# First block of a two-block transformer kernel: another deal of the row-block sums, two weight splits moved ahead of the second modulation, the mixer's modulation chunks moved by one place, and the output product done in split parts

### What does this kernel compute?

```python
mod = (jax.nn.silu(c) @ w_ada[i] + b_ada[i]).reshape(B, N_ADA, D)[:, :, None, :]   # six vectors of 1024
h = _rmsnorm(x, norm1_w[i]) * (1.0 + mod[:, 1]) + mod[:, 0]                        # hc: the same for ctx
gq, gk, gv, gz, gg, rq, rk, rv, rg = jnp.split(h @ w_in, IN_SPLIT_POINTS, axis=-1) # w_in: 1024 x 3616
# rq and rk are rotated (rope); gated linear attention and retention, both ways, give o_g and o_r
o_g = _head_rmsnorm(o_gf + _flip(o_gb), gla_norm_w) * jax.nn.silu(gg)
o_r = _head_layernorm(o_rf + _flip(o_rb), ret_norm_w) * jax.nn.silu(rg)
out = jnp.concatenate([o_g, o_r], axis=-1) @ w_out                                 # 256x1024 @ 1024x1024
x = x + mod[:, 2] * x_out
h2 = _rmsnorm(x, norm2_w[i]) * (1.0 + mod[:, 4]) + mod[:, 3]
x = x + mod[:, 5] * _expert_choice_ffn(h2, w_router[i], ...)                       # 16 experts, 17 MB each
```

### What does the change do?

Five edits, all in the first block.

1. ACT's `w1_high(2)`, `w1_high(3)` and DVE's `w1_low(2)`, `w1_low(3)` (the weights of step 1) move ahead of the copy and the addition of the fourth modulation chunk.
2. The 64 pieces are dealt to nine steps instead of eight, `x_columns(3)` goes from step 4 to 5 and `x_columns(7)` from step 8 to 9; the last `modulation` of this stage goes from step 9 to 10. The rotated copies of `rope` no longer lie in the buffer of `srg` but in two of the sum buffers, so that GpSimd waits for `x_columns(6)`, and ACT no longer waits for `rope` before step 12.
3. In the mixer PE does chunk 9 after the scores, 10 and 11 one place later, and 12 after the first head of retention.
4. The output product is split: ACT makes high parts of `w_out` (`out1_high`) and of the mixed heads (`mix_high`), DVE the low parts (`out1_low`, `mix_low`), and `project_half` uses `split_product`. `mix1_ready` now counts the eight low parts, and SP waits for all of them.
5. SP issues expert load 2 after load 0 instead of before.

```diff
-        UNITS1 = 28
+        UNITS1, UNITS_OUT1 = 28, KT
...
-            return srg[:, 2 * (n % 2):2 * (n % 2) + 2, :]
+            return view(b1_end + 512 + 512 * (n % 2), 2, T)
...
-        X_PIECES = (12, 10, 10, 10, 10, 4, 4, 4)
-        X_COLS_AT = {2: (0,), 3: (1,), 4: (2, 3), 5: (4,), 6: (5,), 7: (6,), 8: (7,)}
+        X_PIECES = (10, 8, 8, 8, 10, 5, 5, 6, 4)
+        X_COLS_AT = {2: (0,), 3: (1,), 4: (2,), 5: (3, 4), 6: (5,), 7: (6,), 9: (7,)}
...
-            sp.wait_ge(S("mix1_ready"), 2)
+            sp.wait_ge(S("mix1_ready"), 8)
             ada_load(ADA_LATE)
             ada_load(ADA_LATE + 1)
...
             expert_load(1)
-            expert_load(2)
             sp.wait_ge(S("tile_in"), PROJ1_END[-1] + 4)
             expert_load(0)
             sp.wait_ge(S("tile_in"), PROJ1_END[-1] + KT)
-            for n in (3, 6, 7):
+            for n in (2, 3, 6, 7):
                 expert_load(n)
...
-            pool.wait_ge(S("x_acc"), 8 * XADA)
+            pool.wait_ge(S("ada_cols"), ADA_FIRST + XADA - 1)
...
             def project_half(mt, half):
 
-                src = (mix_g, mix_r)[half]
+                pe.wait_ge(S("w_lo_ready"), UNITS1 + mt + 1 + LEAD)
                 for k in range(4):
-                    c_ = mt % 4 * P
-                    m = mm(out1_bank(mt), slot(W_OUT1_SLOT[mt // 4], KT, 512)[:, 4 * half + k, c_:c_ + P], src[:, k, :],
-                           half == 0 and k == 0, half == 1 and k == 3)
+                    if mt == 0:
+                        pe.wait_ge(S("mix1_ready"), 4 * half + k + 1)
+                    m = split_product(out1_bank(mt), (out1_hi[mt % 4][:, 4 * half + k, :], out1_lo(mt)[:, 4 * half + k, :]),
+                                      (mix_hi[half][:, k, :], mix_lo[half][:, k, :]), half == 0 and k == 0, half == 1 and k == 3)
...
             first_high(0, 1)
+            w1_high(2)
+            w1_high(3)
             ada_out(3)
             first_high(4, 0)
-            w1_high(2)
-            w1_high(3)
...
-                if p == 12:
-                    act.wait_ge(S("rope_out"), 4)
...
             A(rs[:, 0:8], rs[:, 0:8], ACT.Sqrt).then_inc(S("hn_rms"), 1)
-            ada_out(12)
+            ada_out(11)
+            out1_high(0)
+            out1_high(1)
             for hh in range(RH):
                 act.wait_ge(S("or_ps"), hh + 1)
                 A(orr[:, hh, :], PB[6 + hh % 2][:, 0:T], ACT.Copy).then_inc(S("or_out"), 1)
+                if hh == 1:
+                    mix_high(0)
+                if hh == 2:
+                    out1_high(2)
+                    out1_high(3)
...
             first_apply(0, 1)
+            w1_low(2)
+            w1_low(3)
             modulation(4, [(0, 4, 8), (0, 12, 16)], 7)
             scales(0, first=4)
             first_apply(4, 0)
-            w1_low(2)
-            w1_low(3)
...
-                if p == 9:
+                if p == 10:
                     modulation(ADA_FIRST + XADA, [(0, 16, 48)], 7)
...
             def head_mix(g, banks):
                 o_, w_, dst = ((og, "gnorm", mix_g), (orr, "rnorm", mix_r))[g]
                 for hh in range(4):
-                    i_ = V.scalar_tensor_tensor(dst[:, hh, :], o_[:, hh, :], v0(w_, 4)[:, hh:hh + 1],
-                                                PB[banks[hh // 2]][:, hh % 2 * T:(hh % 2 + 1) * T], ALU.mult, ALU.mult)
-                i_.then_inc(S("mix1_ready"), 1)
+                    V.scalar_tensor_tensor(dst[:, hh, :], o_[:, hh, :], v0(w_, 4)[:, hh:hh + 1],
+                                           PB[banks[hh // 2]][:, hh % 2 * T:(hh % 2 + 1) * T], ALU.mult, ALU.mult) \
+                        .then_inc(S("mix1_raw"), 1)
+                    if g and hh:
+                        mix_low(g, hh - 1)
+                if g:
+                    mix_low(g, 3)
```

More of the change, by code:

```diff
@@ L468, in build, with out1_raw, out1_lo @@
         wgz_hi, wgz_lo = wgz_parts[:, :, 0:32], wgz_parts[:, :, 32:64]
-        UNITS1 = 28
+        UNITS1, UNITS_OUT1 = 28, KT
+        out1_hi = [parts32r(f"out1_hi{n}", at_, KT, P)
+                   for n, at_ in enumerate((b3_end, B1["rktm"][0], B1["rq"][0], B1["sgg"][0]))]
+        assert B1["Sg"][0] <= b3_end and b3_end + KT * P <= B1["Sr"][0]
+        out1_raw_lo = [parts32r(f"out1_lo{n}", n * KT * P, KT, P) for n in range(8)]
+        mix_hi = [parts32r(f"mix{n}_hi", at_, 4, T) for n, at_ in enumerate((B1["gv"][0], B1["gq"][0]))]
+        mix_lo = [parts32r(f"mix{n}_lo", at_, 4, T) for n, at_ in enumerate((B1["gv"][0] + 1024, B1["rv"][0] + 1024))]
+        def out1_raw(mt):
+            return view(W_OUT1_SLOT[mt // 4] * SLOT + mt % 4 * KT * P, KT, P)
+        def out1_lo(mt):
+            return out1_raw_lo[4 * W_OUT1_SLOT[mt // 4] + mt % 4]
         def unit1_raw(u):
@@ L890, in _ @@
             pool.dma_start(resid[:, :, T:N2], ap["ctx2T"]).then_inc(S("second_in"), 16)
-            pool.wait_ge(S("mix1_ready"), 2)
+            pool.wait_ge(S("mix1_ready"), 8)
             at = PERS + names2["cR"][0]
@@ L2020, in _, with out1_high, mix_high @@
             i_.then_inc(S("Sr_out"), 1)
+            def out1_high(mt):
+                if mt % 4 == 0:
+                    act.wait_ge(S(f"slot_full{W_OUT1_SLOT[mt // 4]}"), OUT1_LOADED[mt // 4])
+                if mt == 2:
+                    act.wait_ge(S("rsc_ps"), RH)
+                if mt >= 4:
+                    act.wait_ge(S("tile_in"), PROJ1_END[-1] + mt - 3)
+                A(out1_hi[mt % 4], out1_raw(mt), ACT.Copy).then_inc(S("w_hi_ready"), 1)
+            def mix_high(g):
+                for hh in range(4):
+                    act.wait_ge(S("mix1_raw"), 4 * g + hh + 1)
+                    A(mix_hi[g][:, hh, :], (mix_g, mix_r)[g][:, hh, :], ACT.Copy).then_inc(S("mix1_hi"), 1)
             act.wait_ge(S("hn_step"), 2)
             A(rs[:, 0:8], rs[:, 0:8], ACT.Sqrt).then_inc(S("hn_rms"), 1)
-            ada_out(12)
+            ada_out(11)
+            out1_high(0)
+            out1_high(1)
             for hh in range(RH):
@@ L2653, in _ @@
             scored(2)
+            out1_low(0)
             dve.wait_ge(S("hnorm_ps"), 2)
@@ L2656, in _ @@
             scored(3)
-            dve.wait_ge(S("or_out"), 4)
+            for hh in range(4):
+                mix_low(0, hh)
+            for mt in range(1, 4):
+                out1_low(mt)
+            dve.wait_ge(S("or_out"), 6)
             dve.wait_ge(S("hnorm_ps"), 3)
```

56 lines of the change are left out of this document (32 added, 24 removed).

### What did one profiled run look like?

How to read it: one execution, slowest core, us unless ns; L and a number is a source line. 1 busy time by engine, 2 the same in 40 slices (tenths; PEclk the granted TensorE clock), 3 DMA queues, 4 the chain that set the end, 5 groups by cost and what they waited for, 6 DMA issues and landing times.

```text
span 1726.7 us, 30433 instructions
## 1 busy us (share of the span) xinstructions
PE 1626.2 (94%) x12972; PEld 1252.3 (73%) x12972; DVE 924.1 (54%) x1783; ACT 545.9 (32%) x945; POOL 63.4 (4%) x120
## 2 busy tenths in 40 slices
PE   6999999999999899998989999989999999899998
PEld 4899677565655555555555557959999998599998
DVE  4875644334643121121112126987888887787776
ACT  3243323402301100000000004456555555474443
POOL 0001001000000000000000000000000000000000
PEclk9999999999999999999999999999999999999999
DMA  9975849999999999999999998464445352655430
GB/s 389 354 243 199 352 167 425 403 424 424 425 424 424 424 425 424 424 424 426 425 425 423 425 425 357 171 244 147 176 172 189 146 220 103 263 195 183 166 140 24
DMA packets 66998, 527.64 MB, mean 306 GB/s; under 512 B 6697, under 2 KB 16169, under 8 KB 28864
## 3 DMA queue, kind: packets, MB, share of 16 engines
q1 hardware_dynamic: 52320, 471.18, 67.8%
q0 software_dynamic: 14560, 54.75, 8.0%
HBM read 523.81 MB, written 1.05 MB: 304 GB/s over the span
## 4 chain that ended last, share of the span: by engine, by line
PE 65%; DMA 23%; DVE 9%; ACT 2%; issue 1%; SPq 0%; DVEq 0%; ACTq 0%
PE bank L932 65%; DMA big<-in_w_exp_gate 8%; DMA big<-in_w_exp_down 7%; DMA big<-in_w_exp_up 5%; DVE big L2985 2%; DVE w_lo L2357 2%; DMA big<-in_w_ada 2%; DVE big L2357 1%; DMA big<-in_ada_half 1%; DMA big<-in_ada_w 1%; DVE big L2496 1%; DVE big L3042 1%; ACT w_hi L2176 0%; DVE big L3117 0%; DVE big L3101 0%
## 5 line engine op out<-in xcount | busy, mean ns | idle before, releaser
L932 PE MATMUL bank<-big 128*32 128x352 f32 (+10 forms) x7376 | 944.6, 408 | 82.2 <-DMA big<-in_w_exp_down 27.3
L932 PEld LDWEIGHTS bank<-big 128*32 128x32 f32 (+4 forms) x7376 | 577.1, 143 | 437.5 <-issue 271.6
L2357 DVE TENSOR_TENSOR w_lo<-big,w_hi 128x1024 fp32r<-128x1024 f32 x212 | 257.6, 1222 | 83.0 <-ACT w_hi L2317 53.1
L932 PE MATMUL bank<-h_lo,w_hi 128*128 128x256 f32 (+1 forms) x1040 | 296.3, 285 | 0.0
L932 PE MATMUL bank<-h_hi,w_hi 128*128 128x256 f32 (+1 forms) x896 | 257.3, 287 | 7.0 <-DVE h_lo L2388 3.3
L932 PE MATMUL bank<-h_hi,w_lo 128*128 128x256 f32 (+1 forms) x896 | 255.1, 285 | 0.0
L932 PEld LDWEIGHTS bank<-h_lo,w_hi 128*128 128x128 f32 x1040 | 198.6, 191 | 0.7
L2357 DVE TENSOR_TENSOR big<-big 128x256 f32<-128x256 f32 (+6 forms) x223 | 115.2, 526 | 156.5 <-ACT big L2152 131.5
L932 PEld LDWEIGHTS bank<-h_hi,w_hi 128*128 128x128 f32 x896 | 171.6, 191 | 10.7 <-issue 5.2
L2317 ACT ACTIVATE w_hi<-big 128x1024 fp32r<-128x1024 f32 x120 | 127.0, 1058 | 146.8 <-PE bank L932 146.8
L932 PEld LDWEIGHTS bank<-h_hi,w_lo 128*128 128x128 f32 x896 | 171.8, 192 | 0.7
(11 more groups left out here) (269 smaller groups left out, 1401.9 us busy)
## 6 DMA issues: line engine op xcount, KB each, us to landing
big<-in_w_exp_gate SPq DMA_DIRECT2D x64, 1408.0 KB, 22.1
big<-in_w_exp_up SPq DMA_DIRECT2D x64, 1408.0 KB, 21.2
big<-in_w_exp_down SPq DMA_DIRECT2D x48, 1536.0 KB, 22.1
big<-in_mlp_w SPq DMA_DIRECT2D x32, 2048.0 KB, 8.1
big<-in_w_in SPq DMA_DIRECT2D x17, 2048.0 KB, 10.3
big<-in_u_w POOLq DMA_DIRECT2D x64, 512.0 KB, 9.4
big<-in_ada_w SPq DMA_DIRECT2D x12, 2048.0 KB, 10.3
big<-in_ada_half SPq DMA_DIRECT2D x24, 1024.0 KB, 9.0
```

What stands on the lines that cost most here:

```text
L932: return nc.tensor.matmul(o, l, r, start=start, stop=stop)
L2357: return V.tensor_tensor(o, a, b, op)
```

### How long did it take before?

| | |
|---|---|
| median of 3 runs | 1728.18 us (1726.42 to 1728.59) |
| profiled execution: its own time | 1728.54 us |
| profiled execution: span | 1726.7 us |
| PE busy | 1626.2 us, 94% |
| DVE busy | 924.1 us, 54% |
| ACT busy | 545.9 us, 32% |
| mean transfer rate | 306 GB/s |

### Faster or slower?

The kernel now needs 0.73% more time.

The changed kernel takes 1740.82 us (median of 4 runs, 1738.62 to 1742.47) against 1728.38 us (1726.42 to 1728.86): ratio 1.0073, 95% interval 1.0061 to 1.0085, 12.4 us slower. The profiled execution took 1742.47 us with a span of 1740.6 us, 13.9 us more than the span before.

A forecast was written before the change was run, and what follows sets the result against it. PE was taken to bound the kernel before 254 us, the DMA transfers the expert stage after mix1_ready. Projection +9.5, mixer and output product +1.1 and hole -1.3 gave +9.3 us: 1737.5 us, range 1732.5 to 1742.

The forecast's parts named there:

- the likeliest case: Whole kernel: two new PE waits in the projection with low clock behind them; 1737.5 us, own range 1735 to 1740, chance 0.50.
- the third stall: Mixer: ACT, blocked on a late w_out, copies the retention heads late; about 4 us more, 1741.5 us, chance 0.12.
- Edit 1 and the first steps: Projection start: the waits at 47.21 and 78.46 us go, gaining 1.56 and 1.40 us, together 3.0 us.
- The wait in step 7: End of step 7: PE waits for chunk 6's last two pieces, behind splits needing its own last tile; costs 5.3 us.
- The wait in step 10: End of step 10: PE's decay matmuls wait for DVE's bias addition, behind that step's two w1_low; costs 4.0 us.
- x_columns(5) hidden: After step 5: the needed 48 pieces are done before PE comes, with 0.6 us to spare; no wait.
- The clock: Behind each of the two new waits: 3.4 us at half speed, 1.6 us each, 3.2 us in all.
- The rival without clock: Projection: PE waits twice but its clock holds; 6.1 us over, 1734.3 us, chance 0.17.
- The mixer and the output product: Up to mix1_ready: mixer order about 0, low parts +2.0 us, head means 0.9 us earlier; net +1.1 us.
- The output tiles at 2.84 us: Output product: a split tile takes 2.84 us against 3.45 unsplit, saving PE 0.61 us a tile, 4.9 us in all.
- PE's pace: Expert stage: rival that PE, not the transfer queue, sets the pace; 5.6 us over, 1733.8 us, chance 0.08.
- The hole: Expert stage start, 315 to 320 us: PE being earlier fills the gap in the transfers; -1.3 us.

The follow-up runs named there:

- c1_deal2: Changed kernel with the last modulation back in step 9 and pieces dealt 10, 8, 10, 10, 10, 6, 4, 4, 2; 1726.67 us, 0.9993 of the kernel before.
- a1_deal: Changed kernel with only the pieces dealt anew, 10, 8, 8, 8, 10, 6, 6, 4, 4 (56 done after step 6); 1738.24 us, 1.0054 of the kernel before.
- a2_modulation: Changed kernel with only the last modulation of the projection (bias addition) put back from step 10 to step 9; 1734.57 us, 1.0031 of the kernel before.
- a4_busy: Changed kernel with PE doing matmuls nobody reads (24 and 18) ahead of the waits in steps 7 and 10; 1735.54 us, 1.0043 of the kernel before.
- c2_mixer_order: c1_deal2 with edit 3 undone, mixer chunks 9 to 12 where they were; 1726.29 us, 0.9985 of the kernel before.
- c3_unsplit: c1_deal2 with edit 4 undone, output product in fp32 and mix1_ready counted to 2; 1727.36 us, 0.9996 of the kernel before.
- b4_deal: Kernel before with edit 1 and pieces dealt 10, 8, 8, 10, 10, 6, 6, 6, column steps as before; 1727.65 us, 0.9997 of the kernel before.
- a3_both: Changed kernel with the deals of a1_deal and the modulation place of a2_modulation together; 1731.21 us, 1.0015 of the kernel before.

### Why was the prediction right, and where its sizes were off?

The forecast was 1737.5 us and slower; 1740.82 us was measured, inside the range, 0.8 us above the likeliest case's own range. It is nearer to the 1741.5 us of the third stall, which did not come. The mechanism is the one forecast: two waits at the places named, with low clock behind them. That the number came so near is in part luck: of the profiled 13.9 us, 1.1 at the start, 0.7 ahead of step 1 and 1.4 at the end were in no term. By its steps:

- **Edit 1 and the first steps, -3.0 us.** Held in c1_deal2 (2.18 + 0.82 = 3.0 us). In the changed kernel PE ends the tiles of step 7 at 117.76 us from the first matmul, before at 120.54: 2.8 us. Step 1 starts at 47.12 us instead of the 45.6 us forecast, 1.1 us of it the late start; the late landing covers the rest. Edit 1 alone gave 1.8 us at the end of the projection, where 1.56 were forecast, with 0.5 of it at the bank.
- **The wait in step 7, 5.3 us.** 5.38 us, from 130.46 to 135.84 us, where the chain that was named gives it; but DVE's own backlog would have given it too, 0.13 us longer, so that the size agrees partly by luck. Its cause was seen by half: mending the order alone (a1_deal) leaves 3.17 us, of which the reload is 1.3 us and six pieces behind the low parts of step 6 are 1.8 us (estimates above). The step that fell short is "before the change there were 56 pieces after step 5": that is a count, and says nothing of when a piece is done. Before, DVE's pieces ran ahead of the columns by a whole step: in the earlier trace rows its low parts waited 1.47 us for ACT, and not for its pieces.
- **The wait in step 10, 4.0 us.** 3.99 us, from 169.16 to 173.15 us, and a2_modulation takes it away.
- **x_columns(5) hidden.** No such wait in the trace.
- **The clock, 3.2 us.** The term that was mis-sized. I took a stretch of 3.4 us for each wait, from two rows of the expert stage; behind the longer wait it was 6.8 us (10.2 in a2_modulation), so 3.2 + 1.6 = 4.8 us, and 4.6 us by a4_busy. The rival without clock is refuted by the same run.
- **The mixer and the output product, +1.1 us.** +1.63 us. The sum is near, its parts were not: edit 3 was taken as 0 and costs about 1 us (c2_mixer_order), the low parts as +2.0 less 0.9 and cost 0.4 to 1.8 us, by whether the clock is counted. The loads are issued at 268.62 us, where 264 to 265 were forecast. The idle ahead of the scores is 2.85 us where 2.8 were forecast, and the low clock moved there from chunk 12, so that by and large it neither cost nor gave anything.
- **The third stall** did not come, though `w_out` did land late: less the 12.8 us by which start and projection are later, ACT's 246.59 us are 233.8, 2.8 us after the 231 us expected and just under the 3 us that were to decide. ACT waited 8.05 us for it and copied the retention heads at 248.50 us, and PE is busy 27.43 of 28 us from 240 to 268 us. That it had banks enough to go on is the likely reason; no run tests it.

ACT and windows after, for this point:

```profile
246.59 2.00 ACT L2037 ACTIVATE out_hi<-big 128x1024 fp32r<-128x1024 f32 x2 [8.05 <-DMA big<-in_w_out]
248.50 0.64 ACT L2052 ACTIVATE big<-bank 128x256 f32<-128x256 f32 x2
```

```profile
240.00:268.00 28.00, 27.43 (x162) 19.75 (x161) 19.13 (x31) 8.41 (x17) 0.00 (x0) 1.00 0.36 141
```

- **The output tiles at 2.84 us.** The last two end 2.88 us apart, against 3.45 in the earlier trace rows:

```profile
282.22 0.48 DVE L2726 SCALAR_TENSOR_TENSOR big<-bank,big 128x256 f32<-128x256 f32 x1 [2.06 <-PE bank L946]
...
285.10 0.48 DVE L2726 SCALAR_TENSOR_TENSOR big<-bank,big 128x256 f32<-128x256 f32 x1 [2.06 <-PE bank L946]
```

The Trainium skill (FP8 and Floating Point Precision, TensorE Precision Notes) would have put the unsplit tile at four passes against three, a ratio of 1.33. Measured it is 3.45 / 2.88 = 1.20. That PE's pace doesn't set the expert stage holds: the share is 1.01 after too.

- **The hole, -1.3 us.** -1.86 us up to the last expert load, and the window at 325 us has share 1.00. More came back than the hole that I had counted. c3_unsplit shows that the split product gives it, 1 to 3 us on that way, for what it costs ahead of `mix1_ready`: edit 4 as a whole is worth nothing that can be told.
- **Not foreseen: +1.4 us at the end.** Behind the last expert load the changed kernel has a low stretch of 6.8 us at 1156 us (window below), which before has not. Of the eleven profiled kernels the five with this stretch (after, a1_deal, a2_modulation, c2_mixer_order, c3_unsplit) take 711.9 to 713.3 us from the last load to the end, the six without it 709.9 to 711.9. What decides whether it comes stays open: no edit is common to the five alone.

Window after, in the work behind the experts' loads:

```profile
1156.00:1162.80 6.80, 6.80 (x40) 3.51 (x40) 4.82 (x11) 2.43 (x6) 0.00 (x0) 0.51 0.91 340
```

Edit 5 and the new place of the rotated copies were not run by themselves. They are in c1_deal2, which is no slower than before, so together with the rest of it they cost nothing that can be told.

So the profiled 13.9 us are the two waits with their clock (14.0 to 14.2 us), the mixer (1.6 us) and what was in no term at the start and the end (1.1 and 1.4 us), less the early gain (2.8 us) and the hole (1.9 us); that is 13.4 to 13.6 us, and the rest is not assigned. With the deal of c1_deal2 and the addition in step 9 the loss is gone, with edit 3 undone as well the kernel is 0.15% faster than before, and edit 1 alone, 0.19%, is as good as all of it.

### What carries over to other kernels?

When work is spread by hand over an engine's spare time, a count of pieces ahead of the consumer is only the first check; the time at which each is done, with the reload of its buffer, is the second, and a lead of a step or more is what hides both. The pieces that stand behind a late input in one step must also fit into it. A consumer whose input stands behind something that needs the consumer's own last tile waits for the whole chain, here 5.4 us. And a wait on the matrix engine in a stage where it is the bound has to be priced with the clock behind it: here 9.4 us of waiting cost about 14 us. A small wait that tips the clock can cost more than a larger one that doesn't: 1.29 us and about 1.6 us of clock in b4_deal, against 1.89 us alone in the kernel before.

### What did the runs show that was not expected?

The length of a wait doesn't tell whether the clock falls. In step 7 of b4_deal it fell behind a wait of 1.29 us, in c1_deal2 it stayed at 1.00 behind one of 0.82 us; but in the kernel before it stayed at 1.00 behind waits of 1.89 and 1.40 us. The plainest case is the wait of 2.85 us ahead of the scores, the same in seven kernels: in a4_busy and c3_unsplit the clock stayed at 1.00 behind it, in after, a1_deal, a2_modulation and c1_deal2 it was low for 3.4 us, in a3_both for 6.8 us. Nor is a long wait needed: the low stretch at 223.60 us before has none over 0.81 us in the 15 us ahead of it. Windows of the kernel before:

```profile
47.00:50.40 3.40, 3.19 (x27) 3.22 (x28) 3.03 (x9) 2.07 (x5) 0.00 (x0) 1.00 1.04 434
78.40:81.80 3.40, 3.34 (x28) 3.37 (x29) 3.40 (x4) 0.00 (x0) 0.00 (x0) 1.00 0.97 412
```

What comes behind isn't in proportion either. In after PE was busy all through 136 to 142 us and the clock stayed at 0.50. The low stretches at the waits in step 7 lasted 6.8 us (waits of 3.17, 3.44 and 5.38 us), 10.2 us (5.68 us) and 3.4 us (1.29 us). Matmuls that nobody reads held it at 1.00, for 4.6 us of gain. What decides whether the clock falls, and for how long, stays open here.
